# A block of four mixers with its projections, norms and output projection laid out anew

## What was changed

It edits the mixers alone, from the first chunk to the end of w_out, and the slabs behind them.

- Chunks are taken in another order (CHUNKS): 10, 11, 12, 3, 4, 5, 13 beside the preparation, 6 to 9 beside the MLA jobs, 15 to 20 beside the SB jobs, 14 alone between SB and NSA. A slab is split in halves, one in each of two quarters.
- The preparation sums squares by matmuls that leave the sum on every partition, and takes the Ln of a batch and then the Exp of that batch in PSUM (`act_inverse`): latents, NSA's q and k, MLA's k and q. MLA's q is made two heads at a time in four pairs of matmuls (64 columns of each of two heads, then the rope parts of all four, and these rotated), k in two. q stays unscaled: its inverse is the scale of the exponent in an MLA job, and VectorE multiplies the lowest logit by it (128 x 1).
- Steps are split so that the reader of a result stands in a later step than its maker (`tok`/`toke`, `rev`/`reve`, `gt`/`gte`, `cl`/`cexp`/`cw`). In SB the running product becomes a step `scan`, one job later. A turn of jobs is pt, qk, (scan,) av.
- The compressions are cut into quarters between chunk quarters, and the Silu becomes a Sigmoid and a multiply.
- Between SB and NSA stands one batch of norms (`brs`: compressed k, conv group, MLA and SB group) with chunk 14 around it, and VectorE's multiplies (`bre`). `gt` 4 to 7, the gates and the compressed softmax are laid between the first NSA jobs.
- w_out becomes two passes. The first has the six parts that don't need NSA (`wo`, 48 pieces of 3 matmuls): 39 pieces lie between the NSA jobs from the ninth job on, 9 after the last; `wor` adds each of its 8 outputs to x. The second (`woutb`, one slab with parts 2 and 3, 48 matmuls) follows `gt` 2 and 3, and its 8 outputs are added again.
- Rope constants, MLA's second weights, latents and SB's running products lie in x's tile, which the first norm has read by then; SP loads them after that norm, and x again after the last SB `scan`, ahead of the slab four behind chunk pair 10.

```diff
-    L = [("win", i) for i in range(9)] + [("cw1", i) for i in range(4)] + [("win", i) for i in range(9, 11)]
-    L += [("wout", i) for i in range(4)]
+    L = [("win", i) for i in range(9)] + [("cw1", 0), ("cw1", 1), ("win", 9), ("cw1", 2), ("cw1", 3), ("win", 10)]
+    L += [("wout", i) for i in range(4)] + [("woutb", 0)]
...
+CHUNKS = (0, 1, 2, 10, 11, 12, 3, 4, 5, 13, 6, 7, 8, 9, 15, 16, 17, 18, 19, 20, 14)
...
+def jobs(lo, hi):
+
+    out = []
+    for k in range(lo, hi + 3):
+        turn = []
+        if lo <= k - 2 < hi:
+            turn.append(("pt", k - 2))
+        if k < hi:
+            turn.append(("qk", k))
+        if lo <= k - 1 < hi and 16 <= k - 1 < 32:
+            turn.append(("scan", k - 1))
...
-    prep = [[("rope",), ("cqn",)], [("q", 0)]] + [[("qsum", h - 1), ("q", h)] for h in range(1, 4)]
-    prep += [[("qsum", 3), ("qrs",)], [("qs", 0), ("qs", 1)], [("qs", 2), ("qs", 3)], [("kvn",)], [("kv", 0)]]
-    prep += [[("ksum", h - 1), ("kv", h)] for h in range(1, 4)]
-    prep += [[("ksum", 3), ("krs",)], [("ks", 0), ("ks", 1)], [("ks", 2), ("ks", 3)], [("vml",)]]
...
-    conv1 = chunk(18, 4) + chunk(19, 4) + chunk(20, 4) + [[], [("yasum",)], [("yan",)]]
-    conv1 += [[("gsq", 1, 0)], [("gsq", 1, 1)], [("gsq", 2, 0)], [("gsq", 2, 1)], [("grs", (1, 2))]]
-    conv1 += [[("gt", c)] for c in range(4, 8)]
...
+    prep = [[("rope",), ("lsq",)], [("lsum",)], [("lrs",)], [("q",)], [("kv",)], [("qe",)], [("kve",), ("kre",)], [("vml",)],
+            [("vmle",), ("nsq", 0), ("nsq", 1), ("nsq", 2)], [("nsum", 0), ("nsum", 1), ("nsum", 2)], [("nrs",)],
+            [("nsc",), ("ksq", 0), ("ksq", 1)], [("kk",), ("ksum", 0), ("ksum", 1), ("ksq", 2), ("ksq", 3)],
+            [("ksum", 2), ("ksum", 3), ("qsq", 0), ("qsq", 1)], [("qsum", 0), ("qsum", 1), ("qsq", 2), ("qsq", 3)],
+            [("qsum", 2), ("qsum", 3)], [("krs",)], [("ks",)]]
+    one = chunk(10) + chunk(11) + chunk(12) + chunk(3) + chunk(4) + chunk(5) + chunk(13)
...
+    two = chunk(6) + chunk(7) + chunk(8) + chunk(9)
+    two = behind(two, *((h + 2, ("rev", h)) for h in range(4)), *((h + 3, ("reve", h)) for h in range(4)), (8, ("t8add",)))
+    cmps = [[[("cmp", x, q)] for q in range(4)] for x in range(2)]
+    three = chunk(15) + chunk(16) + cmps[0]
+    three += behind(chunk(17), (1, ("hid", 0)), (2, ("cmpt", 0)), (3, ("hd", 0))) + chunk(18) + cmps[1]
+    three += behind(chunk(19), (1, ("hid", 1)), (2, ("cmpt", 1)), (3, ("hd", 1)))
+    three += behind(chunk(20), (0, ("kc",)), (1, ("kcq",)), (2, ("kcs",))) + [[("yasq",)], [("yasum",)]]
+    three = behind(three, *((2 * i + 12, ("gsq", 1, i)) for i in range(4)))
+
+    J = behind(jobs(0, 32), *((22 + 4 * i, ("gsq", 2, i)) for i in range(4)))
     out = [x for turns in zip(chunk(0, 8), chunk(1, 8)) for t in turns for x in t]
...
-    out += interleave((prep, 18), (proj_sb, 29))
-    out += interleave((jobs(0, 16), 16), (proj_nsa, 28))
-    out += [("zeros",)]
-    out += interleave((jobs(16, 32), 16), (compress, 13), (conv0, 4))
-    out += interleave((jobs(32, 64), 32), (conv1, 26))
-    return out + [("gsq", 0, 0), ("gsq", 0, 1), ("grs", (0,)), ("gt", 2), ("gt", 3)]
+    out += [x for t in chunk(2) for x in t]
+    out += interleave((prep, 18), (one, 28))
+    out += interleave((J[:16], 16), (two, 16))
+    out += [("zeros",), ("bl", 0), ("bl", 1)]
+    out += interleave((J[16:], 19), (three, 34))
+    out += [("w", 14, 0, 4), ("brs",)] + [("w", 14, q, 4) for q in range(1, 4)] + [("bre",)]
+    four = [[("kct",), ("tok", 14)], [("toke", 14), ("gt", 4)], [("csoft",), ("gte", 4)], [("gt", 5)],
+            [("cl",), ("gte", 5)], [("gt", 6)], [("cexp",), ("gte", 6)], [("cw",), ("gt", 7)], [("gte", 7)], [("cT",)], [("cTe",)]]
+    passes = [[("wo", c, q)] for c in range(8) for q in range(6)]
+    passes = behind(passes, *((6 * c + 6, ("wor", c)) for c in range(7)))
+    early, late = four + passes[:-9], passes[-9:]
+    out += interleave((jobs(32, 64), 35), (early, len(early)))
+    out += [("grs",)] + [x for t in late for x in t] + [("wor", 7), ("gt", 2), ("gt", 3), ("gte", 2), ("gte", 3)]
+    return out
...
+        X = P.xT
...
+        M.wq = X[:, 2:4, :]
+        M.wkv = X[:, 4, :]
+        M.cq = [X[:, 5, :], X[:, 6, :]]
+        M.kv = X[:, 7, :]
...
+                o, b = take(("q", x), 2 + x)
+                cols = slice(128 * x, 128 * x + 128)
+                mm(o[:, :], M.wq[:, 0, cols], M.cq[0], start=True, stop=False)
+                mm(o[:, :], M.wq[0:64, 1, cols], M.cq[1][0:64, :], start=False, stop=True).then_inc(Z.full[b], 1)
...
+            for i in range(4):
+                t = mm(PS[6][:, 4 * h + i:4 * h + i + 1], x[0:96, 128 * i:128 * i + 128], ones[0:96, 0:1],
+                       start=True, stop=True)
+            t.then_inc(Z.bsum, 1)
...
+        elif kind == "wo":
+            c, q = step[1:]
+            if q == 0:
+                live["out", c] = pe_project(pe, P, ("wo", c), ("wout", c // 2), c % 2, lambda k: out_ready(P, OUT_ORDER[k]),
+                                            lambda k: P.hh[:, OUT_ORDER[k], :], lambda k: P.hl[:, OUT_ORDER[k], :],
+                                            order=range(6), parts=6)
+            next(live["out", c])
...
+    for c in range(8):
+        pe_whole(pe, P, ("wout", c), ("woutb", 0), c % 2, lambda t: out_ready(P, 2 + t % 2),
+                 lambda t: P.hh[:, 2 + t % 2, :], lambda t: P.hl[:, 2 + t % 2, :], order=(c // 2 * 2, c // 2 * 2 + 1))
...
+def act_inverse(act, P, sums):
+
+    for u, b, p, w, n in sums:
+        o = P.PS[b][0:p, 0:w]
+        act.did(act.act(o, o, ACT.Ln, scale=1.0 / n, bias=P.epst[0:p, :]))
+    act.settle()
+    for u, b, p, w, n in sums:
+        o = P.PS[b][0:p, 0:w]
+        act.act(o, o, ACT.Exp, scale=-0.5).then_inc(P.Z.inv, 1)
...
+                    scale = M.rq[:, 1, 4 * J.h + J.i:4 * J.h + J.i + 1]
...
+                    tt(low, low, M.rq[:, 0, 4 * J.h + J.i:4 * J.h + J.i + 1], ALU.mult).then_inc(Z.sb, 1)
...
+        elif kind == "scan":
+            J = JOBS[step[1]]
+            n = J.n
+            C, p = M.C[J.s], M.P[J.p][:, 0:n]
+            dve.wait_ge(*banks.evac(("qk", J.k)))
+            dve.wait_ge(Z.zeros, 1)
+            if J.k >= 18:
+                dve.wait_ge(Z.pd, J.k - 17)
+            dve.did(dve.e.tensor_tensor_scan(wide(C[:, 511:512], [-1, n]), wide(M.L[J.s][:, n - 1:n], [-1, n]),
+                                             wide(P.ones, [0, n]), 1.0, ALU.mult, ALU.mult))
+            dve.settle()
+            tt(p, p, C[:, 513 - n:513], ALU.mult).then_inc(Z.pd, 1)
...
+            for j, told in enumerate((Z.yan, Z.evac[b])):
+                stt(M.ya[j][:, :], M.ya[j][:, :], V(P, "on", j), PS[b][:, :], ALU.mult, ALU.mult).then_inc(told, 1)
+            dve.wait_ge(Z.gr, 1)
+            for g in (1, 2):
+                for i in range(4):
+                    x, k = M.y[:, i, 256 * g:256 * g + 256], 4 * g + i
+                    ts(x, x, M.sc[:, 2, k:k + 1], None, ALU.mult, ALU.bypass).then_inc(Z.yn, 1)
...
+        elif kind == "wor":
+            dve.wait_ge(Z.x, 256)
+            dve_residual(dve, P, ("wo", step[1]), step[1], None)
+    dve_slab(dve, P, ("woutb", 0))
+    for c in range(8):
+        dve.wait_ge(*banks.evac(("wo", c)))
+        dve_residual(dve, P, ("wout", c), c, None)
+        dve_sum_squares(dve, P, "ffn", c)
...
+    sp.wait_ge(Z.xn, 8)
+    dma(M.cs, con("cos", 2 * S)).then_inc(Z.mla, 16)
+    dma(M.wq, a["wq"]).then_inc(Z.mla, 16)
+    dma(M.wkv, a["wkv"]).then_inc(Z.mla, 16)
...
+        if P.slabs[n - NRAW] == ("win", 10):
+
+            sp.wait_ge(Z.pd, 16)
+            for c in range(KC):
+                dma(P.xT[:, c, :], a["xT"][c]).then_inc(Z.x, 16)
+        if P.slabs[n - NRAW] == ("win", 3):
+
+            sp.wait_ge(*banks.evac(("bias", 0)))
```

More of the change, by code:

```diff
@@ L178, in evac @@
         return self.evac_[b], n
-def chunk(c, parts, first=(), after=()):
-    out = [[("w", c, q, parts)] for q in range(parts)]
-    out[0] = list(first) + out[0]
-    out[-1] = out[-1] + list(after)
-    return out
+CHUNKS = (0, 1, 2, 10, 11, 12, 3, 4, 5, 13, 6, 7, 8, 9, 15, 16, 17, 18, 19, 20, 14)
+PLACE = {c: i for i, c in enumerate(CHUNKS)}
+OUT_ORDER = (0, 1, 4, 5, 6, 7, 2, 3)
+UNITS = {u: i for i, u in enumerate((
+    "cq0", "cq1", "kv", "n0", "n1", "n2", "k0", "k1", "k2", "k3", "q0", "q1", "q2", "q3", "kc"))}
@@ L495, in agcol, with pieces @@
     return P.ag[:, o:o + 1]
+def pieces(P, p, part=None):
+    n = 6 if P.slabs[P.split_order[p]][0] == "wout" else 8
+    return slice(0, n) if part is None else slice(n // 2 * part, n // 2 * part + n // 2)
 def arrival(P, n):
@@ L782, in pe_mix @@
             J = JOBS[step[1]]
-            _, before = banks.claim(step, 6)
-            pe.wait_ge(Z.evac[6], before)
+            o, _ = take(step, 6)
             pe.wait_ge(*banks.evac(("pt", J.k)))
```

831 lines of the change are left out of this document (401 added, 430 removed).

## What the kernel has to compute

```python
SEQ, D_MODEL, GROUP_WIDTH, HEAD_DIM = 512, 1024, 256, 64     # four groups, four heads each

def first_block(x, ...):
    h = rms_norm(x, norm1_w[l])
    cols = split_cols(h @ w_in[l], IN_SIZES)
    y_a = short_conv_mixer(...)        # b_gate * (conv3(c_gate * u) + bias)
    y_b = nsa_mixer(...)               # compressed, selected and windowed attention, gated by a sigmoid
    y_c = mla_mixer(...)               # q, k, v from normed latents, rope, q and k normed, causal softmax
    y_d = stick_breaking_mixer(...)    # sigmoid(z) times the running product of 1 - sigmoid(z)
    y = jnp.concatenate([y_a, y_b, y_c, y_d], axis=-1).reshape(B, S, N_GROUPS, GROUP_WIDTH)
    y = rms_norm(y, out_norm_w[l].reshape(N_GROUPS, GROUP_WIDTH)).reshape(B, S, D)
    x = x + y @ w_out[l]
    h2 = rms_norm(x, norm2_w[l])
    return x + jnp.square(jax.nn.relu(h2 @ ffn_w1[l])) @ ffn_w2[l]

def reference(x, ...):
    x = first_block(x, ...)
    return second_block(x, ...)        # conformer conv + MLP, HGRN2 + MLP, final norm: untouched
```

## Where the time went without the edit

| | |
|---|---|
| three runs, us | 2340.91, 2336.86, 2337.84; median 2337.84 |
| profiled execution | 2333.14 us, of it 2331.4 us span |
| TensorE busy | 2126.1 us (91%), 8918 matmuls |
| VectorE, ScalarE busy | 1261.4 us (54%), 841.8 us (36%) |
| table loads of ScalarE | 57, 1283 ns each |
| granted clock of TensorE, mean | 0.938 |

### Its profile

One profiled execution on the slowest core, in us unless ns is written; L12 is line 12 of the kernel. 1 busy time (PEld: TensorE's weight loads), 2 busy tenths in 40 slices (PEclk: granted clock), 3 DMA queues, 4 the chain that ended last, 5 costly groups with the idle time before them and its releaser, 6 DMA issues.

```text
span 2331.4 us, 22348 instructions
## 1 busy us (share of the span) xinstructions
PE 2126.1 (91%) x8918; PEld 1612.9 (69%) x8918; DVE 1261.4 (54%) x1856; ACT 841.8 (36%) x1121; POOL 127.6 (5%) x112
## 2 busy tenths in 40 slices
...
GB/s 200 37 72 19 91 0 37 0 73 119 215 181 183 214 91 55 36 55 18 80 146 188 209 181 186 103 63 73 55 55 55 73 19 59 104 97 103 92 89 37
DMA packets 33473, 219.05 MB, mean 94 GB/s; under 512 B 3733, under 2 KB 4533, under 8 KB 7897
## 3 DMA queue, kind: packets, MB, share of 16 engines
q1 hardware_dynamic: 33368, 217.62, 25.5%
...
...
## 4 chain that ended last, share of the span: by engine, by line
PE 76%; DVE 13%; ACT 7%; issue 3%; DMA 0%; SPq 0%; DVEq 0%; ACTq 0%
PE ps L574 21%; PE ps L576 20%; PE ps L575 20%; DVE cy L1949 6%; PE ps L796 2%; ACT L135 2%; PE ps L772 2%; PE ps L984 2%; PE ps L1017 1%; PE ps L779 1%; ACT R L139 1%; DVE nrm_sq L1636 1%; PE ps L809 1%; PE ps L1005 1%; DVE wl L1597 1%
## 5 line engine op out<-in xcount | busy, mean ns | idle before, releaser
L574 PE MATMUL ps<-hh,wh 128*128 128x512 f32 x1576 | 650.3, 413 | 75.7 <-DVE cu L1939 27.4
L575 PE MATMUL ps<-hl,wh 128*128 128x512 f32 x1576 | 627.8, 398 | 0.0
L576 PE MATMUL ps<-hh,wl 128*128 128x512 f32 x1576 | 627.3, 398 | 0.0
L574 PEld LDWEIGHTS ps<-hh,wh 128*128 128x128 f32 x1576 | 304.3, 193 | 182.9 <-issue 59.9
L1597 DVE TENSOR_TENSOR wl<-raw,wh 128x2048 fp32r<-128x2048 f32 (+1 forms) x171 | 340.3, 1990 | 148.4 <-ACT wh L139 148.4
L139 ACT ACTIVATE wh<-raw 128x2048 fp32r<-128x2048 f32 (+1 forms) x152 | 281.4, 1852 | 308.0 <-PE ps L576 245.2
L576 PEld LDWEIGHTS ps<-hh,wl 128*128 128x128 f32 x1576 | 303.2, 192 | 67.7 <-issue 0.6
L575 PEld LDWEIGHTS ps<-hl,wh 128*128 128x128 f32 x1576 | 304.3, 193 | 60.8 <-issue 2.2
L1653 DVE SCALAR_TENSOR_TENSOR xT<-ps,mod,xT 128x512 f32<-128x512 f32 x80 | 59.8, 749 | 165.2 <-PE ps L576 164.7
L1949 DVE SCALAR_TENSOR_TENSOR cy<-cu,vec,cy 128x512 f32<-128x512 f32 x124 | 144.0, 1162 | 4.4
L576 PE MATMUL ps<-ffnHh,wl 128*128 128x512 f32 x256 | 99.6, 389 | 0.0
...
## 6 DMA issues: line engine op xcount, KB each, us to landing
...
```

The lines of the kernel that those rows point to most:

```text
L574: pe.e.matmul(out, wh[:, k, c], xh(k), start=i == 0, stop=False)
L575: pe.e.matmul(out, wh[:, k, c], xl(k), start=False, stop=False)
L576: t = pe.e.matmul(out, wl[:, k, c], xh(k), start=False, stop=i == KC - 1)
```

## Timing with the edit

The edit saved 4.8% of the run time.

The changed kernel takes 2224.55 us (median of four runs, 2224.24 to 2224.58) against 2337.35 for the kernel before beside it (2335.29 to 2340.91): a ratio of 0.9516, 95% interval 0.9499 to 0.9532. The forecast was 2221. The span of the profiled execution fell from 2331.4 to 2222.7 us, with a mean clock of 0.963 for TensorE instead of 0.938. The table loads of ScalarE between the first projection and the end of w_out are 12; they were 30.

The account below looks back on a forecast made before the run. The mixer was taken as bound by TensorE through its gaps and clock. Gains of 25.5 + 26 + 38 + 8 + 19 = 116.5 us from 2333.1 give 2216.6, with 4.7 for the median 2221 us; range 2190 to 2290.

Parts of the forecast that it names:

- had to fall by 20 us: SB and NSA stages: the forecast counts as wrong if together they fall by less than 20 us.
- The rival of the NSA stage at the lower level: NSA stage: clock stays at the lower level, 53 us more, 2274 us (2248 to 2300); chance 0.20.
- Preparation, 78 forecast: Preparation: TensorE work 66 us plus 12 us of open norm chains, 78 us, gain 25.5 us.
- SB, 80 forecast: SB jobs: TensorE work 71.5 us plus 8 us for a held scan and the start, 80 us, gain 38.
- the waits of the earlier trace rows: SB stage: waits for second sigmoid (22.4 us), behind compression matmuls (22.0) and for logits (24.8) go.
- NSA, 127 forecast: Transition and NSA jobs with pieces: 36 + 68 + 15 + 8 = 127 us against 135.4, gain 8.
- The 36 of the transition: From SB to w_out's first piece, including the first eight NSA jobs: 36 us, followed step by step.
- the 68: Other 24 NSA jobs (41.5 us) and 39 w_out pieces (26.5 us): 68 us together at the upper level.
- the terms that were added: NSA stage: 15 us for starting at the lower clock level, 8 us for four compressed outputs and stalls.
- Tail, 25 forecast: Tail: 10 + 2.5 us before the second pass, 48 matmuls 11, VectorE's residual and sum 1.5; 25 us, gain 19.
- keep their pace: Rival for the jobs: engine turn-round sets their pace, MLA and SB gain nothing, 2301 us; chance 0.08.
- too thin: Rival from the first MLA job on: mixture too thin for the upper clock level, 58 us slower, 2396 us; chance 0.06.

Follow-up runs that it names:

- e1: Changed kernel with all 48 pieces of w_out's first pass behind the last NSA job, none between the jobs: 2263.3 us.
- e3: Kernel before, with two added f32 matmuls of ones by 384 columns ahead of the logits of each of the 32 NSA jobs: 2353.4 us.
- e6: Changed kernel with chunks 15 to 19 and both compressions in one piece ahead of the other 13 SB jobs: 2261.9 us.
- e9: Changed kernel with five added matmuls of no use in the preparation's first TensorE gap, ahead of MLA's q: 2215.7 us.
- e4: Changed kernel with the running product of each SB job back in the turn of its own logits: 2224.8 us.
- e10: Changed kernel with VectorE adding the next residual before the last output's square in w_out's second pass: 2218.4 us.

## Looking back

### Why the prediction was right, and where it was not

**The bound** was named rightly: TensorE through its clock and its gaps. e1, e3 and e6 show the clock at work in the NSA and SB stages. Over the whole mixer it is not the only large part. An estimate from the earlier trace rows and the windows above takes a stage's length less TensorE's busy time as idle, and the busy time times what the clock lacks to 1.00 as the price of the clock. By it the 113 us gained are 46 of idle time (72.9 before, 26.8 after), some 53 of clock (81 and 27) and some 14 of TensorE's own work. So idle time counts for nearly as much as the clock; how much of it the matmuls between the jobs fill, and how much the later readers and the batches of norms save, the runs don't tell apart. The SB and NSA stages, which had to fall by 20 us for the forecast to hold, fell by 54.6 (253.1 to 198.5). The rival of the NSA stage at the lower level did not come, yet e1 shows that its mechanism is real: it is what the jobs do without pieces. The Trainium skill, "TensorE: Matmul & The Clock Gate", Part 4: PE-mode transpose, which stood beside that rival, agrees with e1 (0.50 with TensorE busy for 81.00 of 81.00 us) as far as that goes; no run here tells the transposes from the jobs' matmuls over 64 columns. The transposes were busy for only some 21 of the 92 us from 304.5 to 396.7 in e1, so that they alone make the level is not shown.

**Preparation, 78 forecast, 91.1 measured: the step that failed.** The open parts of the three norm chains were put at 2.6, 4 and 5.5, 12 us in all; they are 3.9, 5.1 and 2.6, 11.6 in all. TensorE's own work was put at 66, and 77.92 us at 0.85 are 66 at the upper level. What the sum left out is the clock behind a gap. The q matmuls were taken at 1.03 us each, the pace of the earlier trace rows at the upper level, and ran at twice that from 61.15 to 77.15; the clock stayed low up to 81.7. e9 prices it at 8.8. The gap behind NSA's sums costs the same way, with less work behind it (107.8 to 111.9).

**SB, 80 forecast, 81.0 measured, by a reason that was half wrong.** The forecast had the waits of the earlier trace rows go. One of them came back in e4 and cost 3 us, and the wait for logits is still there. What went is the lower clock and TensorE's idle time: 93.3 us of TensorE at 0.67 are 62.5 at the upper level, three more chunks are 16.5, together 79, and of 24.4 us of idle time 0.3 are left. Two terms of the sum were off and cancel: the 8 us for a held scan and the start did not come, and TensorE's work, put at 71.5, was 80.7, of it the compressions 14.7 instead of 10.5.

**NSA, 127 forecast, 117.5 measured.** The 36 of the transition held (36.5), but its steps aren't written out, and TensorE's 28.41 us there ran at 0.67, some 9 us of it the price of the clock. So how much of that match is luck stays open. In the stage of the pieces 13 us came over the 68, not by the terms that were added: TensorE idled for 0.1 us, and 80.93 us at 0.96 hold only some 3 for the clock, which was back from 309 on and did not fall again. The other 10 are TensorE's own work, 77.7 at the upper level, in which the four compressed outputs are 2.7 us.

**Tail, 25 forecast, 25.5 measured, with two errors that cancel.** The chain to the second pass took 10.6 instead of 12.5, the pass 14.9 instead of 12.5, since its first eight matmuls started 0.43 us apart, the pace of the lower level (some 1.6 us), and from the third output on VectorE and ScalarE set its pace, 1.99 us an output:

```profile
401.55 0.68 DVE L1713 TENSOR_TENSOR xT<-ps,xT 128x512 f32<-128x512 f32 x1
...
402.27 0.63 ACT L139 ACTIVATE nrm_sq<-xT 128x512 f32<-128x512 f32 x1 [1.36 <-DVE xT L1713]
...
402.93 0.69 DVE L1677 TENSOR_TENSOR nrm_acc<-nrm_acc,nrm_sq 128x512 f32<-128x512 f32 x1 [0.70 <-ACT nrm_sq L139]
...
403.54 0.68 DVE L1713 TENSOR_TENSOR xT<-ps,xT 128x512 f32<-128x512 f32 x1
...
404.28 0.50 PE L618 MATMUL ps<-hh,wh 128*128 128x512 f32 x1 [0.34 <-DVE xT L1713]
```

The residual (401.55), its square (402.27), the sum (402.93) and the next residual (403.54) follow one another, and TensorE waits for the residual at 404.28; e10 takes this apart.

**Edits costed at nothing.** The multiply of 128 x 1 took 160 ns, the low end of its range, beside 48.40 us of TensorE in 50.2:

```profile
L1871 DVE TENSOR_TENSOR mst<-mst,mrq 128x1 f32<-128x1 f32 x16 | 2.6, 160 | 0.6
```

SP waited for the last running product, and nothing stood behind it that was late: w_out's first piece needs its slab 40 us after that product.

```profile
SPq L2277 <- DVE mP L1886: 18.4, 1, 18.4
```

**The rivals.** The jobs did not keep their pace (MLA 50.2 us, TensorE busy for 48.4 of them), and the mixture was not too thin: 0.97, 1.00 and 0.96. The forecast for the whole is 3.6 us off because 13 too little in the preparation stand against 10 too much in NSA, and because the 4.7 us added for the median took up most of the rest: the changed kernel's profiled execution lies at its median. The single terms are good to some 13 us, not to 4; that the whole came this close is in part luck.

**Left open.** What brings the clock of the unedited stages to one level or the other (1799.4 to 1804.8 us; the preparation of e3) is not settled. The order of latents' sums and SP's loads was not tried apart.
